# Queries scaled ahead of the second past sums, states and values ahead of weight splits, and a first wait by tile

**Profiler page.** The page is one execution under the profiler, slowest core; times in us unless marked ns, Lnnn a source line. Parts: engine busy times, 40 slices in busy tenths (PEclk is TensorE's granted clock), DMA queues, the critical chain, the costliest instruction groups (busy, mean ns, idle before and its releaser), DMA issues.

```text
span 1282.8 us, 21622 instructions
## 1 busy us (share of the span) xinstructions
PE 1246.3 (97%) x9485; PEld 1171.6 (91%) x9485; DVE 754.6 (59%) x1192; ACT 510.6 (40%) x782; POOL 102.5 (8%) x106
## 2 busy tenths in 40 slices
PE   7899999999999999999999999999999999999995
PEld 6899989899999999999998999989999999999995
DVE  5667966567766666643345544477766666642235
ACT  4434234626444544442115333326454544442111
POOL 2000000005100000000004200004200000000003
PEclk8899999999999999999999999999999999999998
DMA  8232143413332322222313323213332222322311
GB/s 262 71 100 84 54 131 96 144 34 100 99 99 99 100 90 77 97 91 91 98 58 99 99 99 99 83 50 99 99 99 99 83 83 99 99 91 91 130 58 67
DMA packets 123502, 121.98 MB, mean 95 GB/s; under 512 B 3888, under 2 KB 121593, under 8 KB 123393
## 3 DMA queue, kind: packets, MB, share of 16 engines
q1 hardware_dynamic: 122848, 120.15, 29.1%
q0 software_dynamic: 144, 0.39, 0.1%
q10 hardware_dynamic: 416, 0.07, 0.0%
HBM read 114.44 MB, written 6.55 MB: 94 GB/s over the span
## 4 chain that ended last, share of the span: by engine, by line
PE 82%; DVE 5%; ACT 3%; issue 1%; POOL 1%; DMA 0%; POOLq 0%; ACTq 0%
PE ps L382 22%; PE ps L378 13%; PE ps L380 13%; PE ps L379 13%; PE ps L383 11%; PE ps L405 3%; PE ps L409 2%; DVE w_lo L365 1%; DVE x L1853 1%; ACT w_hi L358 1%; DMA w_raw<-in_w_sc_in 0%; DVE tmp L2013 0%; PE ps L850 0%; DVE tmp L2010 0%; ACT x_parts L1359 0%
## 5 line engine op out<-in xcount | busy, mean ns | idle before, releaser
L378 PE MATMUL ps<-x_parts,w_hi 128*128 128x264 f32 (+1 forms) x1248 | 359.5, 288 | 3.2 <-DVE w_lo L1516 2.8
L380 PE MATMUL ps<-x_parts,w_lo 128*128 128x264 f32 (+1 forms) x1248 | 355.1, 285 | 0.0
L379 PE MATMUL ps<-x_parts,w_hi 128*128 128x264 f32 (+1 forms) x1248 | 353.9, 284 | 0.0
L365 DVE TENSOR_TENSOR w_lo<-w_raw,w_hi 128x2048 fp32r<-128x2048 f32 (+1 forms) x101 | 230.7, 2285 | 126.8 <-ACT w_hi L358 126.3
L382 PE MATMUL ps<-x_parts,w_hi 128*128 128x512 f32 x800 | 284.0, 394 | 0.2
L358 ACT ACTIVATE w_hi<-w_raw 128x2048 fp32r<-128x2048 f32 (+1 forms) x101 | 189.7, 1878 | 162.9 <-DMA w_raw<-in_w_ffn_out 140.7
L378 PEld LDWEIGHTS ps<-x_parts,w_hi 128*128 128x128 f32 x1248 | 236.8, 190 | 13.9 <-issue 5.0
L379 PEld LDWEIGHTS ps<-x_parts,w_hi 128*128 128x128 f32 x1248 | 236.8, 190 | 0.1
L380 PEld LDWEIGHTS ps<-x_parts,w_lo 128*128 128x128 f32 x1248 | 236.5, 190 | 0.0
L383 PE MATMUL ps<-x_parts,w_lo 128*128 128x256 f32 x800 | 223.4, 279 | 0.0
L382 PEld LDWEIGHTS ps<-x_parts,w_hi 128*128 128x128 f32 x800 | 150.2, 188 | 30.8 <-DVE w_lo L365 0.6
(11 more groups left out here) (268 smaller groups left out, 1558.8 us busy)
## 6 DMA issues: line engine op xcount, KB each, us to landing
w_raw<-in_w_ffn_in SPq DMA_DIRECT2D x44, 1024.0 KB, 4.9
w_raw<-in_w_ffn_out SPq DMA_DIRECT2D x16, 1024.0 KB, 5.1
w_raw<-in_w_mix_in SPq DMA_DIRECT2D x13, 1024.0 KB, 5.2
w_raw<-in_w_sc_in SPq DMA_DIRECT2D x12, 1024.0 KB, 4.9
w_raw<-in_w_ffn_out SPq DMA_DIRECT2D x8, 768.0 KB, 4.3
w_raw<-in_w_mix_out SPq DMA_DIRECT2D x4, 1024.0 KB, 5.0
w_raw<-in_w_sc_out SPq DMA_DIRECT2D x4, 1024.0 KB, 4.9
x_tok<-in_x_prompt SPq DMA_DIRECT2D x4, 512.0 KB, 6.2
```

The costliest lines, as they stand in the source:

```text
L365: e.tensor_tensor(w_lo[:, u % WB, 0:k, 0:c], w_raw[:, u % WB, 0:k, 0:c], w_hi[:, u % WB, 0:k, 0:c].bitcast(F32), ALU.subtract).then_inc(lo ...
L378: e.matmul(out, wh, parts[:, 1, k, lo:hi], start=start, stop=False)
L379: e.matmul(out, wh, parts[:, 0, k, lo:hi], start=False, stop=False)
L380: mm = e.matmul(out, wl, parts[:, 1, k, lo:hi], start=False, stop=stop)
```

**Old kernel.**

| what | value |
|---|---|
| time, median of 3 runs | 1282.38 us (1282.38 to 1284.55) |
| time of the profiled execution | 1284.55 us |
| span of the profiled execution | 1282.8 us |
| TensorE (PE) busy | 1246.3 us, 97% of the span |
| VectorE (DVE) busy | 754.6 us, 59% |
| ScalarE (ACT) busy | 510.6 us, 40% |
| mean granted TensorE clock | 0.989 of full speed |
| TensorE's share of the chain that ended last | 82% |

**Computes.**

```python
D_MODEL, SEQ, DEC_BATCH, DEPTH = 1024, 512, 8, 2
D_FF = D_MODEL * 11 // 4

def gla_retention_mixer(x, pos, s_gla, s_ret, w_in, w_gate_up, b_gate, g_gla, g_ret, b_ret, w_out):
    z = x @ w_in
    q_g, k_g, v_g, a_lr, r_g, q_r, k_r, v_r, g_r = jnp.split(z, _split_points(MIX_SPLITS), axis=-1)
    log_a = jax.nn.log_sigmoid(a_lr @ w_gate_up + b_gate) / GLA_TAU
    o_g, s_gla = chunked_gated_linear_attention(q_g * GLA_DK ** -0.5, k_g, v_g, log_a, s_gla)
    o_g = rms_head_norm(o_g, g_gla) * jax.nn.silu(r_g)
    qr, kr = rotary(q_r, pos), rotary(k_r, pos) * RET_DK ** -0.5
    o_r, s_ret = chunked_gated_linear_attention(qr, kr, v_r, log_g, s_ret)
    o_r = group_norm_heads(o_r, g_ret, b_ret) * jax.nn.silu(g_r)
    return jnp.concatenate([o_g, o_r], axis=-1) @ w_out, s_gla, s_ret

def conv_ffn(x, s_ffn, w_in, w_dw, b_dw, w_out):
    u = x @ w_in
    c, s_ffn = causal_dwconv(u, s_ffn, w_dw, b_dw)      # s_ffn: the last two rows of the past
    a, g = jnp.split(c, 2, axis=-1)
    return (jax.nn.silu(g) * a) @ w_out, s_ffn
```

**Modification.** VectorE's past sums become a function per layer. Those of layer 0 stay in place; the masks, the first level's differences, the scaling of the queries and the low part of unit 4 now come before those of layer 1. The scaling waits for four released accumulators instead of six, and TensorE's `level(0)` waits for the six itself. In step 17, ScalarE copies the retention's values before it rounds the next unit; in steps 11 and 17, VectorE updates the states before it takes the low part of the next unit. In the first output projection the first tile's first step waits for one accumulator fewer, and the second tile waits for all.

```diff
@@ TensorE: level(n)
                 if n == 0:
                     e.wait_ge(sem("past_made"), DEPTH + 1)
                     e.wait_ge(sem("q_scaled"), 1)
+                    e.wait_ge(acc_free, 2 * 3)
@@ TensorE: out_wait(n, q)
                 elif n == 0:
-                    e.wait_ge(acc_free, N_MIX)
+                    e.wait_ge(acc_free, N_MIX - 1 if q < 2 else N_MIX)
@@ TensorE: project_short(n, u, count)
                 for k, f in first_half + [(k, f) for f in range(2) for k in range(KD // 2, KD)]:
+                    if (k, f) == (0, 1):
+                        out_wait(n, 2)
                     mm = k_step(e, u, f, k, (0, 1), lambda half: out_acc(2 * f + half, half), h_hi, h_lo,
@@ ScalarE: the loop over the tiles
                 tile_out(u, f)
-                if f == 0:
+                values_first = n == 16
+                if f == 0 and not values_first:
                     stage_hi(e, u + 2)
                 for piece in after[n]:
                     piece()
+                if values_first:
+                    stage_hi(e, u + 2)
@@ VectorE: past sums
-            for l in range(DEPTH):
+
+            def ffn_past(l):
+
                 e.wait_ge(sem("past_turned"), l + 2)
...
                 e.wait_ge(sem("past_made"), l + 2)
+
+            ffn_past(0)
+
@@ VectorE: ahead of the steps, and the steps
             link(e.tensor_copy(masks[:, :, :], mask_rows[:, :, :]))
             level_diff(0)
+            e.wait_ge(acc_free, 2 * 2)
+            e.tensor_scalar(q_g[:, :, :], q_g[:, :, :], GDK ** -0.5, None, ALU.mult).then_inc(sem("q_scaled"), 1)
             stage_lo(e, 4)
+            ffn_past(1)
...
             for n, pieces in enumerate(steps):
-                if n % 2 == 1:
+                states_first = n in (11, 17)
+                if n % 2 == 1 and not states_first:
                     stage_lo(e, 5 + n // 2)
                 if n == 0:
                     e.wait_ge(acc_free, 2 * 3)
-                    e.tensor_scalar(q_g[:, :, :], q_g[:, :, :], GDK ** -0.5, None, ALU.mult).then_inc(sem("q_scaled"), 1)
                     e.wait_ge(sem("q_scaled"), 1)
                     e.wait_ge(sem("cleared"), 3)
                     level_parts(0)
                     level_diff(1)
-                for piece in pieces:
+                for i, piece in enumerate(pieces):
                     piece()
+                    if states_first and i == 0:
+                        stage_lo(e, 5 + n // 2)
```

**Predicted.** TensorE, busy 97% of the span, was taken to bound the kernel. Terms of 6.1, 1.2, 0.9 and 0.6 us sum to 8.8 us; less 0.3 us, 1282.4 - 8.5 = 1273.9 us, range 1271.5 to 1278 us.

**Outcome.** New time over old: 0.9935, so faster.

The changed kernel takes 1274.84 us (median of 4 runs, 1274.45 to 1275.05) against 1282.8 us for the kernel before on the same chip (4 runs, 1282.38 to 1284.55): a ratio of 0.9935, 95% interval 0.9922 to 0.9947, or 7.96 us less (6.8 to 10.0 us by the interval). The profiled execution took 1275.05 us, with a span of 1273.2 us.

A forecast was written before the change was run, and what follows sets the result against it.

The forecast's parts named there:

- the sum: Over TensorE's four mixer waits and the clock behind the first, the predicted gains came to 8.8 us.
- an allowance: 0.3 us left for new small waits, though later layers follow TensorE and nothing should take the gain back.
- the first of the four waits: In the mixer, TensorE's stop for the scaled queries, expected to go: 3.7 us.
- The step that moved the work into VectorE's idling: On VectorE, 4.9 us of masks, differences, low part and scaling fit into 5.49 us of idling; sums end as before.
- The clock's share: Behind the stop for the scaled queries, TensorE's lowered clock was worth 3.2 us at full clock; 2.4 us was taken.
- the first term: At the stop for the scaled queries, 3.7 us of wait and 2.4 us of clock go, together 6.1 us.
- The three small terms: TensorE's mixer waits for copied values, GLA states and last accumulator shrink by 1.2, 0.9 and 0.6 us.
- The feared way to slower: Low parts for two units reach TensorE late; two stops take 12 us against 8.8 us, ending at about 1286 us.

**Why the prediction was right, and which terms were off.**

The prediction was 1273.9 us, in a range of 1271.5 to 1278 us. Measured were 1274.84 us, 7.96 us less than before (6.8 to 10.0 us by the interval), where the sum had 8.8 us and, after an allowance, 8.5 us.

**The main cause is the first of the four waits, together with the low clock behind it.** Before, TensorE stood still for 3.7 us ahead of the first attention level, because VectorE scaled the queries only after the second past sums, the masks, the first level's differences and a weight's low part, all of which it put behind an idling of 5.49 us. With that part of the change alone (scaling, masks, differences and low part moved ahead of the sums) the kernel took 1278.04 us against 1283.27 us, 5.2 us less (interval 3.9 to 7.3 us). The step that moved the work into VectorE's idling was right: the idling fell to 0.56 us, and the second past sums started no later.

**The clock's share was the right mechanism, with a price that varies.** The prediction took 2.4 us for the work that TensorE did at 0.50 (1.2 GHz) after that stop. That the stop lowers the clock was shown by keeping TensorE busy through it with 30 matmuls that nothing reads: the clock stayed at 1.00 (2.4 GHz), and from the start of the first level to that of the second TensorE took 7.05 us, where the traces with the stop have 8.5 to 9.4 us, with the queries no earlier. The kernel became 2.9 us faster (interval 2.1 to 4.5 us); 1.5 to 2.4 us of that lie in this stretch, and some may come from a later stop near 690 us, which lasted 0.9 us in that trace and 2.2 us in the others.

The price of 2.4 us was read from one execution, of 1284.55 us, the longest of its four runs, and in that execution it is right. Two more traces of the same kernel, of 1282.52 and 1282.86 us, show the same stop and a price of 1.5 us each; a fourth trace with the stop, of the kernel with the other three parts alone, shows 2.2 us. The dear execution was not a rare one: of 18 others, eight had its mean granted clock of 0.989 and took 1284.1 to 1284.8 us, though that mean also counts low stretches elsewhere. With 1.5 us in place of 2.4 us the first term becomes 5.2 us, the difference that the run of this part alone measured.

The Trainium skill says of the clock gate (page "TensorE: Matmul & The Clock Gate", section "What's actually happening") that the array's clock is halved after idling, and that the number of slow matmuls at a kernel's start differs between runs of one kernel. This case's traces agree on both: 0.50 behind the stop of 3.7 us, and at the kernel's start matmuls at half speed until 19.6 us in one trace of the kernel before and until about 17 us in two others. Behind the stop in the middle the price varied in the same way, 1.5 us in two executions and 2.4 us in another.

**The three small terms were too small.** Values earlier on ScalarE, states earlier on VectorE and a first output step that waits for one accumulator fewer were counted at 1.2 + 0.9 + 0.6 = 2.7 us. Their waits of 1.2, 0.9 and 0.7 us are gone from the trace. Alone they brought 2.75 us between medians (1280.52 against 1283.27 us, interval 2.2 to 4.9 us), but the stretch that holds all three waits, from the second attention level to the first layer norm, shrank from 214.55 to 211.21 us, and to 211.19 us with these parts alone, while the six traces without them all have 214.5 us. That is 3.3 us, 0.6 us more than was counted.

**No wait that takes the gain back was found, but the rest of the kernel took longer.** The feared way to slower, that low parts of weights taken later would reach TensorE late, did not come: in the mixer the only new wait is one of 0.2 us at a later attention level. From the first layer norm to its end, however, the traced changed kernel took 1000.9 us, against 1000.0 to 1000.3 us in the three traces of the kernel before. Whether the change did this is not shown: the traces of the other four runs, which have one part of the change, a variant of one, or none, range from 999.1 to 1001.0 us.

**So that the sum came this close is in part luck.** The first wait with its clock was worth 5.2 to 6.1 us and the small parts 3.3 us, together 8.5 to 9.4 us; behind them 0.6 to 0.9 us were lost, for a reason that stays open. A clock term that was up to 0.9 us too large, small terms that were 0.6 us too small and an allowance of 0.3 us nearly cancelled, and the interval of the measured gain, 6.8 to 10.0 us, cannot tell these apart.

**What to carry to other kernels.**

A stop of the engine that bounds the kernel can cost more than its length: look at the granted clock behind it before pricing it, and do not take that price from one trace, but from several. Where the executions of a kernel fall into kinds, a small part is better priced by the length of the same stretch in several traces than by the difference of two medians: the three small parts came out at 3.3 us by the one and at 2.75 us by the other. To find such a gain, look for a long idling of a helper engine that stands directly ahead of the work the bounding engine waits for, and fill it with what is already ready. Where the order cannot be changed, work that nobody reads, put into the gap, can buy back the clock's share, here 1.5 to 2.4 us.

**What the runs showed of the hardware that was not expected.**

Stops of nearly the same length, 3.65 to 3.67 us, ahead of the same work, lowered the clock at different moments: in the first trace of the kernel before, the granted clock was 0.50 before the work began again at 58.49 us, in the two later ones it fell around the restart. The window ahead of the restart in the first trace:

```profile
57.00:58.00 1.00, 0.00 (x0) 0.58 0.00 0
```

In the second trace the same window, with the restart in it at 57.67 us, reads 0.95. The price went with the moment: 2.4 us, and 2.2 us in a further trace, where the clock had fallen before the restart, and 1.5 us where it fell around it. What sets the moment was not tried. A stop of 1.5 us at the same place left the clock at 1.00. But the length of a stop alone does not decide: near 690 us TensorE stops for 2.2 us in seven of the eight traces, and in five of these the clock falls to 0.50 behind it, in two, those of the kernel before that were taken later, it does not. The stop in the changed kernel, and the window behind it:

```profile
685.17 0.38 PE L405 MATMUL ps<-x_parts,w_hi 128*128 128x256 f32 x1 [2.19 <-DVE w_lo L365]
```

```profile
685.00:690.00 5.00, 4.65 (x25) 0.66 0.00 0
```

The granted clock of a window is not always what the matmuls show. At the kernel's start the changed kernel's windows say 1.00, and yet its matmuls last 0.41 us, as the same matmuls do at 0.50 from 60.8 to 63.5 us in the first trace of the kernel before. The changed kernel's trace has no record of the clock ahead of 17.4 us, so the 1.00 there is no measurement. The windows and the timeline of TensorE there:

```profile
14.00:16.00 2.00, 2.00 (x11) 1.00 1.09 386
```

```profile
14.45 0.41 PE L378 MATMUL ps<-x_parts,w_hi 128*128 128x256 f32 x1
...
15.09 0.41 PE L378 MATMUL ps<-x_parts,w_hi 128*128 128x256 f32 x1
...
18.10 0.29 PE L378 MATMUL ps<-x_parts,w_hi 128*128 128x256 f32 x1
...
18.45 0.28 PE L378 MATMUL ps<-x_parts,w_hi 128*128 128x256 f32 x1
```

The same matmul (L378, every third one) takes 0.41 us and comes every 0.64 us at 14 to 15 us, and 0.28 us and every 0.35 us at 18 us. Durations of equal instructions are a check on the clock column.
